# Relative-position bias tables: written to memory in final form and read back, in four parts, without flip products

### What is the reference?

```python
def rel_bucket(rel):
    n = jnp.maximum(rel, 0)
    exact = REL_BUCKETS // 2
    nf = jnp.maximum(n, 1).astype(jnp.float32)
    large = exact + (jnp.log(nf / exact) / math.log(REL_MAX_DIST / exact) * (REL_BUCKETS - exact)).astype(jnp.int32)
    large = jnp.minimum(large, REL_BUCKETS - 1)
    return jnp.where(n < exact, n, large)
...
        # dsa_attention: the index score, the selection, the scores with their bias
        act = jax.nn.relu(jnp.einsum('bthd,bsd->bths', iqb, ik).astype(f32) * idx_scale)
        score = jnp.einsum('bths,bth->bts', act, iwb.astype(f32))
        causal = tpos[:, None] >= key_pos[None, :]
        score = jnp.where(causal[None], score, NEG)
        sel = lax.top_k(score, n_keep)[1]
...
        rel = tpos[None, :, None] - sel
        bias = tab[rel_bucket(rel)].transpose(0, 1, 3, 2)
        s = jnp.einsum('bthd,btnd->bthn', qb, k_sel).astype(f32) * scale + bias
```

### What was edited?

`vec` is stored with each head's 640 values repeated 128 times (5.24 MB in all), so that a read whose row p starts at 127 + 639 p gives the table in its final order, straight into `bias`. The store and the read go in four parts of four heads. Part q is stored only when the high part of weight unit q + 2 has been made, and read when its store has landed. The flip products, their copies on ScalarE, the `hankel` buffers and the flipped identity are gone. VectorE waits for all four stores before its first addition into `score`, and for all four reads before attention.

```diff
@@ def pre_moe
-    AUX = ["vec0", "vec1", "ik", "ckvT", "kv"] + [f"bias{h}" for h in range(2 * NH)] \
+    AUX = ["vec0", "vec1", "ik", "ckvT", "kv"] \
         + ["ck", "cv"] + [f"bqT{c}" for c in range(4)] + [f"aqT{c}" for c in range(4)] \
...
@@ def pool(pl)
         pl.wait_ge(aux_out, AUX.index("vec1") + 1)
-        pl.dma_start(io["vec_dram"], vec[:]).then_inc(vec_stored, 16)
-        pl.wait_ge(vec_stored, 16)
         for q in range(4):
-            if q >= 2:
-                pl.wait_ge(aux_made, AUX.index(f"bias{4 * q - 5}") + 1)
-            src = bass.AP(io["vec_dram"].tensor, 4 * q * 5 * P, [[1, P], [5 * P, 4], [1, S]])
-            pl.dma_start(hankel[q % 2][:], src).then_inc(hankel_loaded[q % 2], 16)
+            heads = slice(4 * q, 4 * q + 4)
+            pl.wait_ge(w_hi_made, q + 3)
+            pl.dma_start(io["vec_dram"][heads], vec[heads, :].unsqueeze(1).to_broadcast([4, P, 5 * P])).then_inc(vec_stored, 16)
             if q == 1:
                 pl.wait_ge(aux_out, AUX.index("ik") + 1)
                 pl.dma_start(ikT[HD:P, :], ikT[0:HD, :]).then_inc(ik_copied, 16)
+            pl.wait_ge(vec_stored, 16 * (q + 1))
+            src = bass.AP(io["vec_dram"].tensor, 4 * q * P * 5 * P + P - 1, [[5 * P - 1, P], [P * 5 * P, 4], [1, S]])
+            pl.dma_start(bias[:, heads, :], src).then_inc(bias_loaded, 16)
@@ def tensor(te)
-        def flip_bias(heads):
-            for h in heads:
-                dst = aux_begin(f"bias{h}")
-                te.wait_ge(hankel_loaded[(h // 4) % 2], 16 * (h // 8 + 1))
-                te.matmul(dst, flip[:], hankel[(h // 4) % 2][:, h % 4, :], start=True, stop=True).then_inc(aux_made, 1)
...
-        flip_bias(range(0, 8))
         project_group(G_BQ)
-        flip_bias(range(8, 16))
         project_group(G_AQ)
@@ def scalar(ac)
-                for h in range(8):
-                    aux_copy(f"bias{h}", bias[:, h, :], aux(f"bias{h}"))
...
-                for h in range(8, 16):
-                    aux_copy(f"bias{h}", bias[:, h, :], aux(f"bias{h}"))
@@ def vector(ve)
-        ve.wait_ge(vec_stored, 16)
+        ve.wait_ge(vec_stored, 64)
         for n in range(16):
             add_index(n)
...
         ve.tensor_copy(ident_r[:], ident[:]).then_inc(ident_r_made, 1)
+        ve.wait_ge(bias_loaded, 64)
@@ arrays in memory
-    for n, shape in (("vec_dram", (2 * NH, 5 * P)), ("h2_dram", (S, D))):
+    for n, shape in (("vec_dram", (2 * NH, P, 5 * P)), ("h2_dram", (S, D))):
```

More of the change, by code:

```diff
@@ L68, in pre_moe @@
 def pre_moe(nc, io, sb, sem, bank, mem):
-    ident, flip = mem["ident"], mem["flip"]
+    ident = mem["ident"]
     iw = sb("iw", [P, NT, NH], 17)
@@ L99, in pre_moe @@
     bias = sb("bias", [P, 2 * NH, S], 108)
-    hankel = [sb(f"hankel{i}", [P, 4, S], 140 + 8 * i) for i in range(2)]
     attn_gain = sb("attn_gain", [P, D], 156)
@@ L145, in pre_moe @@
     tab_masked, vec_stored = sem("tab_masked"), sem("vec_stored")
-    hankel_loaded = [sem(f"hankel_loaded{i}") for i in range(2)]
+    bias_loaded = sem("bias_loaded")
     ik_copied, w1_loaded, c_copied = sem("ik_copied"), sem("w1_loaded"), sem("c_copied")
@@ L301, in pool @@
         pl.memset(ident[:], 1.0).then_inc(consts_made, 1)
-        pl.memset(flip[:], 1.0).then_inc(consts_made, 1)
         pl.memset(row_ok[:], 1.0).then_inc(consts_made, 1)
-        pl.wait_ge(consts_made, 3)
+        pl.wait_ge(consts_made, 2)
         pl.affine_select(out=ident[:], in_=ident[:], compare_op=ALU.is_equal, fill=0.0, base=0,
                          pattern=[[-1, P]], channel_multiplier=1).then_inc(consts_made, 1)
-        pl.affine_select(out=flip[:], in_=flip[:], compare_op=ALU.is_equal, fill=0.0, base=1 - P,
-                         pattern=[[1, P]], channel_multiplier=1).then_inc(consts_made, 1)
         pl.affine_select(out=row_ok[:], in_=row_ok[:], compare_op=ALU.is_ge, fill=0.0, base=-31,
@@ L370, in tensor @@
         te.matmul(aux_begin("vec1")[0:2 * NH, 0:P], tab[:], hot[:, 512:5 * P], start=True, stop=True).then_inc(aux_made, 1)
-        te.wait_ge(consts_made, 6)
+        te.wait_ge(consts_made, 4)
         for j in range(8):
@@ L1928, in program @@
     bank = nc.alloc_psum_tensor("bank", [P, 8, 512], F32)
-    mem = dict(ident=sb("ident", [P, P], 16), flip=sb("flip", [P, P], 16.5), x2=sb("x2", [P, NT, D], 172))
+    mem = dict(ident=sb("ident", [P, P], 16), x2=sb("x2", [P, NT, D], 172))
     for n in ("consts_made", "x2_made", "dve_step", "act_step"):
```

### What does the profiler show before the change?

How to read it: one execution, slowest core, us unless ns; L and a number is a source line. 1 busy time by engine, 2 the same in 40 slices (tenths; PEclk the granted TensorE clock), 3 DMA queues, 4 the chain that set the end, 5 groups by cost and what they waited for, 6 DMA issues and landing times. The chain is left out here.

```text
span 1824.5 us, 23521 instructions
## 1 busy us (share of the span) xinstructions
PE 1705.1 (93%) x8030; PEld 1343.0 (74%) x8030; DVE 1424.7 (78%) x1461; ACT 1119.0 (61%) x1124; POOL 217.9 (12%) x234
## 2 busy tenths in 40 slices
PE   5999788889999579999999999999999999999995
PEld 4658545548887558888888888888888888888884
DVE  3369665652344649999999999999999999999994
ACT  3343445662233247777777777777777777777773
POOL 0000000000000220211111121112111111211100
PEclk9999867999999579999999999999999999999998
DMA  7312200003244379999999999999999999999991
GB/s 226 119 36 66 86 1 24 1 14 126 96 141 179 139 232 324 372 375 356 361 374 369 355 365 376 356 364 379 369 359 364 376 370 355 369 371 355 362 368 31
DMA packets 107106, 468.10 MB, mean 257 GB/s; under 512 B 17563, under 2 KB 19803, under 8 KB 74220
## 3 DMA queue, kind: packets, MB, share of 16 engines
q1 hardware_dynamic: 93600, 442.54, 63.6%
q0 software_dynamic: 11344, 24.32, 5.2%
q10 hardware_dynamic: 2108, 0.53, 0.1%
HBM read 459.82 MB, written 23.11 MB: 265 GB/s over the span
## 5 line engine op out<-in xcount | busy, mean ns | idle before, releaser
L1834 DVE TENSOR_TENSOR lo<-raw,hi 128x2048 fp32r<-128x2048 f32 x384 | 869.1, 2295 | 56.6 <-ACT hi L1656 54.5
L1656 ACT ACTIVATE hi<-raw 128x2048 fp32r<-128x2048 f32 x384 | 732.8, 1918 | 162.1 <-PE bank L1447 160.5
L1445 PE MATMUL bank<-hi,xT_hi 128*128 128x512 f32 x1024 | 407.8, 398 | 6.9 <-DVE xT_lo L1839 4.4
L1447 PE MATMUL bank<-hi,xT_lo 128*128 128x512 f32 x1024 | 402.0, 393 | 0.0
L1446 PE MATMUL bank<-lo,xT_hi 128*128 128x512 f32 x1024 | 401.5, 392 | 0.0
L1445 PEld LDWEIGHTS bank<-hi,xT_hi 128*128 128x128 f32 x1024 | 194.2, 190 | 46.0 <-DVE xT_lo L1839 4.8
L1447 PEld LDWEIGHTS bank<-hi,xT_lo 128*128 128x128 f32 x1024 | 193.9, 189 | 41.2
L1446 PEld LDWEIGHTS bank<-lo,xT_hi 128*128 128x128 f32 x1024 | 194.4, 190 | 38.6
L1445 PE MATMUL bank<-hi,aT_hi 128*128 128x512 f32 x512 | 203.2, 397 | 3.4 <-DVE aT_lo L1839 3.4
L1446 PE MATMUL bank<-lo,aT_hi 128*128 128x512 f32 x512 | 200.0, 391 | 0.0
L1447 PE MATMUL bank<-hi,aT_lo 128*128 128x512 f32 x512 | 199.9, 390 | 0.0
(11 more groups left out here) (282 smaller groups left out, 2058.6 us busy)
## 6 DMA issues: line engine op xcount, KB each, us to landing
raw<-w_gate_up SPq DMA_DIRECT2D x256, 1024.0 KB, 8.0
raw<-w_down SPq DMA_DIRECT2D x128, 1024.0 KB, 7.0
w_raw<-w_in SPq DMA_DIRECT2D x16, 1024.0 KB, 5.1
hankel<-vec_dram POOLq DMA_DIRECT2D x4, 1024.0 KB, 6.2
w_raw<-w_out SPq DMA_DIRECT2D x4, 1024.0 KB, 5.0
x_in<-x SPq DMA_DIRECT2D x4, 512.0 KB, 7.0
x<-x SPq DMA_DIRECT2D x1, 2048.0 KB, 7.6
w_raw<-w_branch_a SPq DMA_DIRECT2D x2, 1024.0 KB, 5.7
```

Source lines behind the costliest of these rows:

```text
L1445: te.matmul(out, a[0], b[0], start=first, stop=False)
L1447: return te.matmul(out, a[1], b[0], start=False, stop=last)
L1656: ac.activation(hi[k][:], raw[slot(s, p, m, RAW)][:], ACT.Copy).then_inc(unit_hi, 1)
L1834: ve.tensor_tensor(lo[k][:], raw[slot(s, p, m, RAW)][:], hi[k][:].bitcast(F32), ALU.subtract).then_inc(unit_lo, 1)
```

### How fast was the old version?

| | |
|---|---|
| median of 3 runs | 1827.72 us (1821.4 to 1829.98) |
| profiled execution | 1826.47 us, span 1824.5 us |
| granted TensorE clock, mean | 0.957 |
| busy: TensorE, VectorE, ScalarE, GpSimd | 1705.1, 1424.7, 1119.0, 217.9 us |
| `vec` to memory | 40 KB, issued at 20.69 us, 5.0 us to landing |
| `hankel` from memory | 4 x 1024 KB, 6.2 us to landing each |
| first score of attention added to its bias | 211.4 us |

### What was expected?

TensorE was taken to set the pace where the change acts, then to idle for the chain of stores: 1827.7 us, less 16.9 for flips, plus 53 of idling, gives 1864 us, range 1808 to 2000.

### What happened to the run time?

Change in run time: +9.4%.

The kernel with the change took 1997.99 us (median of 4 runs, 1996.11 to 1999.17) against 1825.4 us before (median of 4, 1821.4 to 1829.98): a ratio of 1.0942, 95% interval 1.0926 to 1.0958. It is slower by 172.6 us.

The account below looks back on a forecast made before the run.

Parts of the forecast that it names:

- the prediction's own worse case: Stores of `vec`: four neighbouring rows share a single engine's rate, about 55 us a part, time near 2000 us; chance 0.3.
- What the removal gives: TensorE between index projections and dsa query projection: both stretches of flips go, 6.9 + 10.0 = 16.9 us off.
- the four stores form a chain which the first index addition waits for: GpSimd waits for each part; VectorE adds the first index term after all four land, last near 131 us.
- The price of a store: Each part of 1.31 MB moves at 64 GB/s on four engines: 20.5 us, about 23 with issue and landing.
- the other terms: Besides the store's price: 16.9 us off TensorE, first store at 38.8 us, third pair of relus due at 77.8 us.
- How the chain reaches the critical path: Ahead of attention: VectorE's first addition waits for all stores, relus run at most four ahead, TensorE idles about 53 us.
- The pacing by weight units: GpSimd's store chain: the first part starts when weight unit 2 is split, at 38.8 us.

### Why was the prediction right in its direction and wrong in its size?

The prediction was 1864 us, with a range from 1808 to 2000 us; the kernel took 1998 us, against 1825 us before. Slower was the forecast, with a chance of 0.68, but by 36 us and not by 173. The time lies in the range only because its upper end was the prediction's own worse case.

1. **What the removal gives: right, a little high.** The forecast took 16.9 us off for the flip products. With these gone and the large store left out too, the kernel took 1811.06 us against 1826.15 us, 15.1 us less; attention began 12.1 us earlier (199.26 against 211.37 us).

2. **That the four stores form a chain which the first index addition waits for: right.** GpSimd waits for each store, and VectorE may not add before the fourth. The first was issued at 39.6 us, where 38.8 was foreseen for its release, and VectorE's first addition began at 264.42 us, when the fourth store had landed. TensorE's three waits ahead of attention (for the latent `ckvT`, the copy of `ikT` and the first addition) are 183.2 us longer than before; less 12 us for the flips that is 171 us, and attention began 173.5 us later.

3. **The price of a store: this step failed.** The sum took it that each of the four source rows keeps one transfer engine busy at 16 GB/s, 64 GB/s together and 23 us a part. Four engines' worth of busy time was there: a stretch with a store alone has 24.1% of 16 engines busy. But they moved 25 GB/s together, so that a part of 1.31 MB took 55.2 us. The fourth landed at 264.7 us instead of 131 us, and these 134 us are the error of 134 us; the smaller misses in the other terms nearly cancel. The worse case that the prediction named and gave 0.3, four neighbours sharing the rate of a single engine, 55 us a part and 2000 us in all, is what happened. Its 55 us rested on a rate of 24 GB/s, which no row read beforehand shows; by the 16 GB/s for one engine that the sum used, it would have been 82 us a part. Nor is 16 GB/s what an engine can do: that was the mean over all transfers of GpSimd's queue, and with the four source rows apart each engine's worth of busy time moved 26 GB/s.

**The main cause.** Each part of the store reads four neighbouring SBUF partitions, 128 times over, and these share a reading path of about 25 GB/s; four such parts, one after the other, hold up everything ahead of attention until 264.7 us. With the sources four partitions apart and the writes to memory as they were, the rate rose from 25 to 105 GB/s at the busy time of four engines as before, and the kernel took 1857.8 us instead of 1998 us. With the 16 heads in one store, 5.24 MB took 55.2 us, as long as a quarter of it had taken, with all 16 engines busy; that kernel took 1843.1 us. That fits four groups of four neighbours at 24 GB/s each; where a group begins and ends was not varied. The Trainium skill ("SBUF — State Buffer", Door 1: the DMA port swizzle) has partitions 0 to 3 on one port, 27.6 GB/s measured for 1 MiB, and 104 GB/s for partitions 0 to 15. From the first figure a part takes an estimated 48 us. The traces agree in kind: 25 GB/s for four neighbours and, with its landing, 95 GB/s for 16 rows, each about a tenth lower, and a part took 55.2 us. The prediction cited the first figure, but its sum did not use it. And by the Trainium skill ("DMA: Bandwidth & Descriptors", Why a DMA increments its semaphore by 16 and not by 1) the number of engines is the largest, up to 16, that divides the outermost size on both sides, which for four rows gives at most four; the busy share of 24.1% agrees.

4. **How the chain reaches the critical path: only in part foreseen.** The forecast knew the wait ahead of the first addition. The copy of `ikT` sits behind the second store in the same queue and held TensorE for 62.13 us, and weight unit 5 landed late beside the first store and held ScalarE for 16.32 us. The copy adds nothing to the cost: issued ahead of that store, its wait fell to 14.8 us and the wait for the addition grew from 104.6 to 153.9 us, and the kernel took 2004.3 us. For the late unit no run tried it, but VectorE's first addition could not begin before 264.4 us in any case. Nor was the wait for the addition the only one that matters. With it taken away, the copy ahead of the second store and the slow stores left, the kernel still took 1956.5 us, since GpSimd cuts the scores only behind its wait for the last store, and VectorE waited 113.9 us for that. What the change costs is the length of the chain, not the one wait at its end.

5. **The pacing by weight units: it acted on the first part alone.** Parts two to four were issued at 96.2, 153.6 and 209.6 us, right behind the part before, while the units that they name had been made by 85.6 us. The first part waited for its unit until 39.59 us; before the change the store of `vec` was issued at 20.69 us. So the chain could start some 19 us earlier, an estimate; no run tried it.

### What carries over to other kernels?

A store that repeats a few rows costs by where the rows lie, not by its bytes alone: check how many groups of neighbouring partitions it reads. If it is cut in parts, cut it so that each part still reads from all groups (here 1854 us in place of 1998). And price the write itself: even the best form tried, one store of all 16 rows, took 1843 us against 1826 before: the write cost it 32 us (1843 against 1811 without it), twice what the missing flips gave back. Whether replicating the rows on the chip first would pay was not tried. A chain of transfers with waits in one engine's program delays everything that stands behind it there, so list what that engine does later before you judge a wait harmless.

### What did the runs show of the hardware that was not expected?

- The transfer engines' busy share does not show their rate: it was 24.1% of 16 engines at 25 GB/s and 25.1% at 105 GB/s, and 100% with 95 GB/s of stores and the weight loads beside them, 150 GB/s in all.
- A store on a shared path holds up other loads too: weight loads of 1 MB, 5.1 us before, took 40.5 us beside the first store, and 12.4 us where the stores' sources lay four partitions apart (medians of the four issued from 36 to 100 us). How the store delays them was not shown.
- With the flips removed, TensorE's granted clock was 0.57 from 70 to 74 us, after an idle stretch of 2.63 us that had not lowered it before; 0.57 is the mean of a stretch, mostly at the lower level of 1.2 GHz. What made the difference was not tried.
